# Attention with maxima from a one-pass product and scores with keys on partitions

**Trace summary.** The page is one execution under the profiler, slowest core; times in us unless marked ns, Lnnn a source line. Parts: engine busy times, 40 slices in busy tenths (PEclk is TensorE's granted clock), DMA queues, the critical chain, the costliest instruction groups (busy, mean ns, idle before and its releaser), DMA issues.

```text
span 1469.4 us, 17989 instructions
## 1 busy us (share of the span) xinstructions
PE 1234.8 (84%) x6132; PEld 979.7 (67%) x6132; DVE 932.3 (63%) x1142; ACT 687.7 (47%) x906; POOL 597.1 (41%) x420
## 2 busy tenths in 40 slices
PE   3799899996999765639996489999999999999990
PEld 2689788885777565634554367777777777777770
DVE  4588421114454476451112489999999999999973
ACT  5501312113544523230111177777777777777752
POOL 5300000003900132123233156677777777777743
PEclk9889999998999977779998599999999999999995
DMA  9646112110110011032111599989767364545417
GB/s 315 218 160 213 43 45 57 43 43 20 24 30 15 1 36 80 1 117 86 72 58 57 174 386 376 377 273 365 245 219 220 93 177 108 164 121 146 140 29 257
DMA packets 106268, 205.89 MB, mean 140 GB/s; under 512 B 4713, under 2 KB 48841, under 8 KB 106225
## 3 DMA queue, kind: packets, MB, share of 16 engines
q1 hardware_dynamic: 96066, 169.51, 32.6%
q0 software_dynamic: 9488, 33.20, 9.9%
q10 hardware_dynamic: 672, 2.62, 0.5%
HBM read 172.24 MB, written 29.93 MB: 138 GB/s over the span
## 4 chain that ended last, share of the span: by engine, by line
PE 62%; DVE 16%; DMA 9%; issue 6%; ACT 4%; POOL 1%; SPq 0%; DVEq 0%; ACTq 0%; POOLq 0%
PE PS L897 8%; PE PS L940 5%; PE PS L939 5%; PE PS L938 5%; DVE w_lo L1739 5%; PE PS L688 4%; PE PS L689 4%; PE PS L690 4%; PE PS L959 4%; PE PS L718 3%; DMA wg<-in_expert_w_gate 3%; PE PS L954 3%; PE PS L955 3%; PE PS L742 2%; PE PS L785 2%
## 5 line engine op out<-in xcount | busy, mean ns | idle before, releaser
L938 PE MATMUL PS<-w_hi,XT_hi 128*128 128x512 f32 x496 | 200.6, 404 | 6.7 <-DVE w_lo L1739 5.1
L1739 DVE TENSOR_TENSOR w_lo<-wg,w_hi 128x1024 fp32r<-128x1024 f32 x93 | 190.3, 2074 | 9.0 <-ACT w_hi L1254 6.9
L940 PE MATMUL PS<-w_hi,XT_lo 128*128 128x512 f32 x496 | 195.2, 394 | 0.0
L939 PE MATMUL PS<-w_lo,XT_hi 128*128 128x512 f32 x496 | 195.0, 393 | 0.0
L1254 ACT ACTIVATE w_hi<-wu 128x1024 fp32r<-128x1024 f32 x124 | 131.5, 1063 | 76.2 <-PE PS L959 68.7
L2051 POOL TENSOR_TENSOR w_lo<-wu,w_hi 128x1024 fp32r<-128x1024 f32 x31 | 104.7, 3376 | 114.7 <-ACT w_hi L1254 114.7
L1739 DVE TENSOR_TENSOR w_lo<-wd,w_hi 128x1024 fp32r<-128x1024 f32 x93 | 148.6, 1625 | 1.5 <-ACT w_hi L1254 1.5
L1254 ACT ACTIVATE w_hi<-wg 128x1024 fp32r<-128x1024 f32 x124 | 124.3, 1058 | 22.8 <-DMA wg<-in_expert_w_gate 21.2
L1254 ACT ACTIVATE w_hi<-wd 128x1024 fp32r<-128x1024 f32 x124 | 124.0, 1062 | 1.1
L1904 POOL MEMSET head_ms<- 128x32 f32 x1 | 0.7, 658 | 285.9 <-DVE PT L1386 285.9
L2051 POOL TENSOR_TENSOR w_lo<-wd,w_hi 128x1024 fp32r<-128x1024 f32 x31 | 88.5, 2856 | 61.1 <-ACT w_hi L1254 61.1
(11 more groups left out here) (331 smaller groups left out, 2598.9 us busy)
## 6 DMA issues: line engine op xcount, KB each, us to landing
wg<-in_expert_w_gate SPq DMA_DIRECT2D x16, 2048.0 KB, 12.7
wu<-in_expert_w_up SPq DMA_DIRECT2D x16, 2048.0 KB, 13.2
wd<-in_expert_w_down SPq DMA_DIRECT2D x16, 2048.0 KB, 10.1
ada<-in_w_ada SPq DMA_DIRECT2D x16, 1024.0 KB, 5.4
w_t<-in_w_in SPq DMA_DIRECT2D x17, 512.0 KB, 3.7
ada_first<-in_w_ada SPq DMA_DIRECT2D x8, 1024.0 KB, 9.1
X<-in_x SPq DMA_DIRECT2D x1, 4096.0 KB, 13.8
acc_rows<-X SPq DMA_DIRECT2D x8, 512.0 KB, 2.6
```

Source lines behind the costliest of these rows:

```text
L938: mm(o, XT_hi[s][:, k, :], hi, start=(k == 0), stop=False)
L939: mm(o, XT_hi[s][:, k, :], lo, start=False, stop=False)
L940: m = mm(o, XT_lo[s][:, k, :], hi, start=False, stop=(k == K - 1))
L1739: return V.tensor_tensor(dst, src, hi.bitcast(F32), ALU.subtract)
```

**Starting point.**

| what | value |
|---|---|
| time, median of three | 1472.4 us |
| the profiled execution's own time | 1471.18 us |
| its span | 1469.4 us |
| mean granted TensorE clock | 0.926 |
| PE, DVE, ACT, POOL busy | 84%, 63%, 47%, 41% |
| projection's last product to attention's first | 353.9 to 365.6 us |
| attention | 365.6 to 497.2 us |
| HGRN2 | 497 to about 659 us with the norms |
| output projection, router, experts | the rest, to 1469.4 us |

**Reference program.**

```python
def fox_attention(q, k, v, log_f):
    F = jnp.cumsum(log_f, axis=-1)
    scale = Dh ** -0.5
    for blk in range(S // Q_BLOCK):              # 8 blocks of 128 queries
        lo, hi = blk * Q_BLOCK, (blk + 1) * Q_BLOCK
        logits = jnp.einsum('bhqd,bhkd->bhqk', q[:, :, lo:hi], k[:, :, :hi]) * scale
        logits = logits + F[:, :, lo:hi, None] - F[:, :, None, :hi]
        mask = (lo + jnp.arange(Q_BLOCK))[:, None] >= jnp.arange(hi)[None, :]
        p = jax.nn.softmax(jnp.where(mask, logits, neg), axis=-1)
        outs.append(jnp.einsum('bhqk,bhkd->bhqd', p, v[:, :, :hi]))
...
# beside it: HGRN2 recurrence and causal pooling; then
merged = jnp.concatenate([o_fox, o_hgrn, o_pool], axis=-1) @ w_out
# then top-1 group, top-2 experts of 16 SwiGLU experts
```

**Change tried.** The copies of q and k out of PSUM now write a high fp32r part (ScalarE) and a low part (VectorE), and both go to DRAM. Each head loads four operands: `qa`, `ka` with the high parts and the rows for F and the maximum, `kb`, `qb` with a high and a low part stacked to 128 rows. The row maxima of a head come from one fp32r product per 512 columns (`fox_max`), the mask included as a product with an identity; VectorE reduces them, TensorE turns the eight columns, VectorE copies them and a DMA writes them as a row of `qa`. The scores are then made with keys on partitions in 12 units of up to 512 queries (`fox_unit`, two fp32r products, and a third for the mask on a diagonal), ScalarE takes the exponential straight to `probs`, and `fox_values` reads it. The maxima of the next head run inside the units of the present one. VectorE makes all three decays inside the attention stage.

```diff
-        QA = [put(f"QA{e}", [P, S], offset=r_at + 8192 * e) for e in range(2)]
-        KA = [put(f"KA{e}", [P, S], offset=r_at + 8192 * e + 4096) for e in range(2)]
-        prob = put("prob", [P, 2, S], offset=r_at + 16384)
-        probT = put("probT", [P, 2, T, P], offset=r_at + 24576)
+        qa, ka, qb, kb = ([put(f"{name}{s}", [P, S], F32R, offset=r_at + 16384 * s + 4096 * n)
+                           for s in range(2)] for n, name in enumerate(("qa", "ka", "qb", "kb")))
+        probs = [[put(f"prob{h}{k}", [P, CH], offset=pt_at + o)
+                  for k, o in enumerate(at_)] for h, at_ in enumerate((
+                      [2048 * k for k in range(4)],
+                      [8192, 10240] + [B_FK * 4096 + 2048 * k for k in range(6)]))]
...
+                if n is not None:
+                    rows, lo_first = (q_rows, 1) if n < PAIRS else (k_rows, 0)
+                    pair = slice(2 * (n % PAIRS), 2 * (n % PAIRS) + 2)
+                    sp.wait_ge(pt_act, b - 2)
+                    sp.dma_start(rows[pair, HD * lo_first:HD * (lo_first + 1), :], pt_hi[n][:].bitcast(F32))\
+                        .then_inc(rows_out, 16)
+                    sp.wait_ge(pt_dve, b - 2)
+                    sp.dma_start(rows[pair, HD * (1 - lo_first):HD * (2 - lo_first), :], pt_lo[n][:].bitcast(F32))\
+                        .then_inc(rows_out, 16)
...
+            def load_head(h):
+                s = h % 2
+                sp.dma_start(ka[s][0:HD, :].bitcast(F32), k_rows[h, 0:HD, :]).then_inc(qk_in[s], 16)
+                sp.dma_start(qa[s][0:HD, :].bitcast(F32), q_rows[h, HD:P, :]).then_inc(qk_in[s], 16)
+                sp.dma_start(ka[s][HD:HD + 1, :].bitcast(F32), f_rows[h:h + 1, :]).then_inc(qk_in[s], 16)
+                sp.dma_start(kb[s][:].bitcast(F32), k_rows[h]).then_inc(qk_in[s], 16)
+                sp.dma_start(qb[s][:].bitcast(F32), q_rows[h]).then_inc(qk_in[s], 16)
+            def load_max(h):
+                sp.wait_ge(nm_up, h + 1)
+                sp.dma_start(qa[h % 2][HD + 1:HD + 2, :].bitcast(F32), nmax_row[:].bitcast(F32)).then_inc(nm_in, 16)
+            sp.wait_ge(qk_rows, 2)
+            load_head(0)
+            load_head(1)
+            load_max(0)
+            for h in range(1, NH):
+                load_max(h)
+                if h + 1 < NH:
+                    sp.wait_ge(st_done, UNITS * h)
+                    load_head(h + 1)
             sp.wait_ge(pooled_up, 2)
             sp.wait_ge(ab_up, PAIRS)
-            sp.wait_ge(qk_in[0], 64 * PAIRS)
...
+            for s in range(3):
+                proj_block(s, 3 + s)
+            pe.wait_ge(f_up, 3)
+            for t in range(T):
+                m = tr(PS[:, 7, t * NH:(t + 1) * NH], f_low[:, tokens(t)], ident[0:NH, 0:NH])
+            m.then_inc(fl_T, 1)
+            with pe.Fori(2, NB // 3) as i:
...
-            def fox_scores(i, n, first):
-                e, q = n // 8, n % 8
+            def fox_max(h, q):
+                s = h % 2
                 if q == 0:
-                    pe.wait_ge(qk_in[e], 64 * i + 64)
...
+                    pe.wait_ge(qk_in[s], 80 * (h // 2) + 80)
+                    if h >= 1:
+                        pe.wait_ge(nm_up, h)
+                if q >= 2:
+                    pe.wait_ge(max_up, T * h + (q - 1 if q < 4 else q))
+                banks = [q % 2] if q < 4 else [0, 1]
+                for c, bank in enumerate(banks):
+                    w = min((q + 1) * P - CH * c, CH)
+                    last = c == len(banks) - 1
+                    mm(PS[:, bank, 0:w], qa[s][0:HD + 1, tokens(q)],
+                       ka[s][0:HD + 1, CH * c:CH * c + w], start=True, stop=not last)
+                m = mm(PS[:, bank, w - P:w], ident_r[:], later_r[:, 0, :], start=False, stop=True)
                 m.then_inc(s_done, 1)
-            def fox_transpose(i, n, first):
...
+            def fox_turn_max(h):
+                pe.wait_ge(max_up, T * (h + 1))
+                tr(PS[0:T, 0, 0:P], nmax[:, h % 2, :], ident[:]).then_inc(nm_T, 1)
+            def fox_unit(h, u):
+                s, v = h % 2, UNITS * h + u
+                half, k, first, w = unit_columns(u)
+                if u == 0:
+                    pe.wait_ge(nm_in, 16 * h + 16)
+                if v >= 2:
+                    pe.wait_ge(p_up, v - 1)
+                o = PS[:, 2 + v % 2, 0:w]
+                diagonal = first == P * k
+                mm(o, ka[s][0:HD + 2, tokens(k)], qa[s][0:HD + 2, first:first + w], start=True,
+                   stop=False)
+                m = mm(o, kb[s][:, tokens(k)], qb[s][:, first:first + w], start=False,
+                       stop=not diagonal)
+                if diagonal:
+                    m = mm(o[:, 0:P], ident_r[:], later_r[:, 1, :], start=False, stop=True)
+                m.then_inc(st_done, 1)
+            def fox_values(h, q):
+                half = q // 4
+                if q % 4 == 0:
+                    pe.wait_ge(p_up, UNITS * h + (4, UNITS)[half])
+                    if h or half:
+                        pe.wait_ge(o_out, 2 * h + half)
                 for k in range(q + 1):
-                    m = tr(PS[:, 4 + k // 4, (k % 4) * P:(k % 4 + 1) * P],
...
+                    at = P * (q - max(k, 4 * half))
+                    m = mm(PS[:, 4, q % 4 * P:q % 4 * P + WIDE], probs[half][k][:, at:at + P],
+                           VA[:, k, h * (HD + 1):h * (HD + 1) + WIDE], start=(k == 0), stop=(k == q))
+                if q % 4 == 3:
+                    m.then_inc(pv_done, 1)
+            pe.wait_ge(qk_rows, 2)
+            for q in range(T):
+                fox_max(0, q)
+            fox_turn_max(0)
+            for h in range(NH):
+                for u in range(UNITS):
+                    fox_unit(h, u)
+                    if u < 2 and h >= 1:
+                        fox_values(h - 1, 6 + u)
+                    if 5 <= u < 9:
+                        fox_values(h, u - 5)
+                    if u >= 4 and h + 1 < NH:
+                        fox_max(h + 1, u - 4)
+                if h + 1 < NH:
+                    fox_turn_max(h + 1)
+                fox_values(h, 4)
+                fox_values(h, 5)
+            fox_values(NH - 1, 6)
+            fox_values(NH - 1, 7)
...
+                if n is None:
+                    A(PT[:, b, 0:HALF], PS[:, 2 * (b % 3), :], ACT.Copy).then_inc(pt_act, 1)
+                    return
+                for h in range(2):
+                    act.wait_ge(proj_mm, 2 * b + 1 + h)
+                    m = A(pt_hi[n][:, h * HALF:(h + 1) * HALF], PS[:, 2 * (b % 3) + h, :], ACT.Copy,
+                          scale=float(HD) ** -0.5 if b < B_HQ else 1.0)
+                m.then_inc(pt_act, 1)
...
-            def fox_pair(i, first):
...
+            def fox_prob(h, u):
+                v = UNITS * h + u
+                half, k, first, w = unit_columns(u)
+                act.wait_ge(st_done, v + 1)
+                if h >= 1 and u in (0, 4):
+                    act.wait_ge(pv_done, 2 * h - 1 + half)
+                A(probs[half][k][:, 0:w], PS[:, 2 + v % 2, 0:w], ACT.Exp,
+                  bias=f_bias[:, k, h:h + 1]).then_inc(p_up, 1)
+            def fox_out(h, half):
+                act.wait_ge(pv_done, 2 * h + half + 1)
+                A(OF[:, 4 * half:4 * half + 4, h, :],
+                  PS[:, 4, :].rearrange("p (q e) -> p q e", e=P)[:, :, 0:HD + 1],
+                  ACT.Copy).then_inc(o_out, 1)
+            for h in range(NH):
+                for u in range(UNITS):
+                    if u == 3 and h >= 1:
+                        fox_out(h - 1, 1)
+                    if u == 10:
+                        fox_out(h, 0)
+                    fox_prob(h, u)
+            fox_out(NH - 1, 1)
...
+                v.wait_ge(pt_act, b + 1)
+                V.scalar_tensor_tensor(
+                    pt_lo[n][:], PS[:, 2 * (b % 3):2 * (b % 3) + 2, :].rearrange("p h e -> p (h e)"),
+                    float(HD) ** -0.5 if b < B_HQ else 1.0, pt_hi[n][:].bitcast(F32), ALU.mult,
+                    ALU.subtract).then_inc(pt_dve, 1)
...
+            v.wait_ge(proj_mm, 2 * NB)
+            for s in range(2):
+                V.memset(qa[s][HD:HD + 2, :].bitcast(F32), 1.0)
+                m = V.memset(ka[s][HD:HD + 2, :].bitcast(F32), 1.0)
                 m.then_inc(qk_rows, 1)
...
-            def fox_pair(i, first):
...
             def decays(i):
-                V.tensor_tensor_scan(b_sum[:, i, :], carry[:], PT[:, B_HF + i, :], 0.0, ALU.mult,
-                                     ALU.add).then_inc(b_up, 1)
-                v.wait_ge(b_up, i + 1)
+                step(V.tensor_tensor_scan(b_sum[:, i, :], carry[:], PT[:, B_HF + i, :], 0.0,
+                                          ALU.mult, ALU.add))
                 V.tensor_tensor(ln_k[:, i, :], ln_k[:, i, :], b_sum[:, i, :], ALU.subtract)                    .then_inc(ab_up, 1)
-            v.wait_ge(consts, 1)
...
+            def fox_reduce(h, q):
```

(181 more changed lines are left out.)

53 lines of the change are left out of this document (18 added, 35 removed).

**Outcome.** The kernel now needs 5.3% more time.

The kernel after takes 1553.5 us (median of four runs, 1540.76 to 1565.69), the kernel before 1471.72 us beside it: a ratio of 1.053, 95% interval 1.050 to 1.056. It is slower by 82 us. A run more than 1.5% above the fastest of its kernel is a slow one (here 1565.69 us), and differences between kernels are taken without such runs: the kernel after then has a median of 1548.9 us, 77 us above the kernel before. The profiled execution has a span of 1556.3 us, against 1469.4 before, and a mean granted clock of 0.882, against 0.926. It took 1558.07 us; two other executions, with 0.895 granted, took 1540.76 and 1548.93.

What follows compares the result with a forecast made beforehand. TensorE was taken to set the pace: six heads at 20.6 us against 22 save 11 to 14 us, against a start about 13 us longer and 1 us of projection; sum near zero, so 1470 us, range 1456 to 1486.

Steps and rivals of the forecast that it cites:

- TensorE's work per head fell: Attention, each head: TensorE's own work falls from about 20.7 to 16.5 us.
- waits took most of it back: Attention: an estimated 4 us of waits a head, giving 20.6 us against 22; six heads save some 11 to 14 us.
- a longer start: Ahead of attention's first scores: about 13 us more, beyond the 11.65 us that TensorE already idles there.
- eight small transposes, 1 us: Projection: it gains eight small transposes, costing 1 us.
- its way to slower: Whole kernel: waits near 6 us a head, from late 1.5 MB loads and a falling clock, about 1484 us; slower 0.37.
- 16.5 us of products and 4 us of waits: Attention, each head: TensorE's own work plus waits for maxima and the turned row, 20.6 us against 22.
- The prediction's three terms: Start: head 0's 1.5 MB landing 2 us more, eight maxima alone 9 us, the row's travel 3 us; about 13 us.
- prices of value products: Attention, each head: 72 half-products at 0.118 us stay, 8.2 us.
- decays made inside attention: Attention: decays leave its path at pair 0, a gain counted inside the 11 to 14 us saved.
- The price of a one-pass product: Attention: a 512-column fp32r product takes 0.23 us start to start; a head's 13824 columns cost about 6.5 us.

**Why the prediction was wrong.**

It said no real change, 1470 us, from a sum in which TensorE's work per head fell, waits took most of it back, and a longer start the rest. The measured time is 1553.5 us. Two causes that the sum hardly held make 55 of the 77 us that were lost (the kernel after has a median of 1548.9 us without its run of 1565.69); a start that is longer than was thought makes nearly all of the rest.

**The main cause in the projection: stores on two DMA engines, 27 us.** The prediction gave the projection "eight small transposes, 1 us", and counted the twelve new stores of 512 KB as nothing. Each store writes `rows[pair, ...]`, whose slowest dimension has two entries, and the trace shows about two of the 16 DMA engines at work, 50 GB/s, 10 us a store. The weight loads stand behind them in the same queue and land in 11.4 us instead of 3.7, and TensorE waits 29 us for them. With each store written as two of 64 rows, and nothing else changed, the loads landed in 3.8 us, the projection ended at 354.9 us instead of 388.8, and the kernel took 1522.1 us instead of 1548.9. The Trainium skill, "DMA: Bandwidth & Descriptors", in the section "Why a DMA increments its semaphore by 16 and not by 1", says how many engines serve a DMA: the largest number up to 16 that divides the slowest dimension larger than one on both sides, here 2, and 16 for 64 rows. Both traces agree, with 50 GB/s against over 300.

**The main cause in attention: TensorE at its half clock level, 28 us.** The prediction's sum was made at full clock; a falling clock stood only in its way to slower, with late loads, at 1484 us together. In the kernel after attention was granted 0.66 of the full clock, and a head at the 1.2 GHz level lasted 34.6 us, where a head with filler products in it takes 22 at full level. With filler products, whose results nothing reads, in TensorE's waits and ahead of attention, on top of the split stores, attention was granted 0.97 instead of 0.70, took 142.2 us instead of 169.7, and the kernel 1493.9 instead of 1522.1 us. More work made it faster, so the cost was the level and not the work.

What keeps the level down is only in part known. TensorE's waits for the maxima are one part: with the maxima overlapped by a second pair of PSUM banks, without any filler, the kernel took 1488.3 us (leaving out its run of 1510.7), and of the 25 us that attention gained 10 were waits and 15 came from a clock of 0.78 instead of 0.70. But the first stretch at half level was no shorter for it. It begins in the idle time ahead of attention; in the kernel before it reaches 4.5 us into attention, in the kernel after 43.6 us. With the maxima left out altogether it still reached 24 us in: a whole head ran at 0.50 with TensorE busy 19.67 of 20.20 us, and later heads ran at 1.00 with 14.3 of 15.4. With the second pair of banks and fillers in the idle start alone, up to a gap of 4 us in which the level fell, the half level lasted 48 us, against 58 without those fillers; with one pair and fillers in the same start and among the maxima, 10 us. So what brings the full level back stays open: no run tells the filled waits from the wider products that filled them. The Trainium skill, "TensorE: Matmul & The Clock Gate", section "What's actually happening", has it that "the default state is throttled, and activity releases the throttle". The traces agree that the level falls in idle time; the head at 0.50 shows that a share of 97% busy in the profile did not release it.

**The head: about as forecast, 20.6 us, and never seen at full clock throughout.** The prediction had 16.5 us of products and 4 us of waits. TensorE was busy 17.1 us in a head with the maxima overlapped and 14.3 us in one with none. In the kernel after one head had the full level for 17.1 of its 23.6 us:

```profile
449.30:466.40 17.10, 14.89 (x103) 13.45 (x103) 4.84 (x7) 7.41 (x14) 0.00 (x0) 1.00 0.22 70
```

TensorE was idle 3.5 us in that head, near the four of the forecast. If the other 6.5 us shrank to half at full level it would take 20.3 us, an estimate; the 22.0 us with 28 filler products in the head bound it from above. So the waits were sized about rightly, and what the sum missed is the clock. Another estimate comes out at the same place. Without the maxima a head takes 15.4 us at full clock, so the rebuilt scores by themselves gain 6.6 us on the 22.0 of before. The maxima cost 2.8 us of products (17.1 against 14.3) and 2.4 us of waits (3.5 us idle against 1.1), which makes 20.6 us. One small slip: 72 half-products at 0.118 us are 8.5 us, not 8.2.

**The start: 20 us longer, not 13.** From the last projection product to the first score it takes 32.1 us (16.9 for the loads, 15.2 for maxima and row), against 11.7 before. The prediction's three terms add up to 14 us: 2 for the loads, 9 for the maxima, 3 for the row. The loads of 1.5 MB cost 5 us more, not 2, and the maxima with the row 15.2, not 12; in the kernel after these run at half level. With split stores and filler products the start takes 32.1 us too (356.9 to 389.0 us), and this is most of the 21 us that are left with both causes taken away: the two traces differ by 19.8 us, which are 20.4 us of start, 3 us of projection's end (356.9 against 353.9) and 1 us behind attention, less 4.6 us that six heads gain (127.1 us against 131.7).

**What held.** The order of the work and the prices of value products (0.12 us a half) and of reductions (0.82 to 1.23 us), and that decays made inside attention cost it nothing visible: none of TensorE's waits there ends with them. The price of a one-pass product held in part: at full clock the score product of 128 rows and 512 columns took 0.24 us start to start, but the one of 66 rows ahead of it 0.28 to 0.34, where 0.23 was taken for both. The sum was made at full clock, with stores free, and both assumptions were about things that the change itself moved.

**What to carry to other kernels.**

Look at the slowest dimension of both sides of every new DMA: with two entries in it, 512 KB took 10 us instead of about 2 (an estimate from the 300 GB/s of the split stores), and whatever stands behind it in the queue pays. When a change makes TensorE's work shorter, ask what its waits will be and price the stage at both clock levels; a chain of product, reduction, product on one PSUM region is such a wait, and a second region took 34 us off the kernel here. A forecast near zero made of large terms on both sides needs a range as wide as those terms.

**What the runs showed of the hardware.**

DMAs with two entries in their slowest dimension moved 50 GB/s in packets of 4096 bytes, 159 ns each, out of SBUF, about two engines' worth, and one issue among them held SyncE for up to 10.9 us. TensorE stayed at its 1.2 GHz level through a whole head with products back to back (busy 19.67 of 20.20 us, the maxima left out), and in the kernel after through one of 34.6 us (busy 32.26). Filler products of no use shortened attention from 169.7 to 142.2 us.
